# Turning the residual for the router instead of the normalised rows, in a two-layer decoder trunk

## The chip, the cores and the metric

The kernel runs on one core of a Trainium2 chip. The time is that of one execution on the device, in microseconds. The core has five engines that run side by side and meet at semaphores: PE (TensorE) multiplies, DVE (VectorE) and ACT (ScalarE) work elementwise, POOL (GpSimd) does elementwise work that has time, SP issues the loads. PE writes only to PSUM, which has eight banks of 512 float32 columns in 128 partitions.

## The reference, cut to what matters

Two layers over 256 rows of 1024 float32. Each layer:

```
p   = h @ w_in[l]
mix = concat(attention(p), gating(p), conv_module(p)) @ w_out[l]
h   = layer_norm(alpha * h + mix, ln_mix_g[l], ln_mix_b[l])
h   = layer_norm(alpha * h + moe(h), ln_ffn_g[l], ln_ffn_b[l])

moe(h):
  scores = sigmoid(h @ w_router)                    # 16 experts in 4 groups
  best group by the sum of its two best biased scores, best two experts in it
  gates  = the two scores over their sum
  out    = sum over experts of gates[:, e] * ((silu(h @ w_gate[e]) * (h @ w_up[e])) @ w_down[e])
```

The place of the change is the second half: the sum `alpha * h + mix`, its norm, the router's product with `w_router`, and the start of the experts. A norm with mean m, inverse deviation r, gain g and shift b in front of a product W can be drawn apart: `((x - m) * r * g + b) @ W = r * (x @ (g * W) - m * sum(g * W)) + b @ W`.

## The kernel before

The 256 rows are two blocks of 128 (`b` = 0, 1). Weights come through a ring of nine slots of 2 MB; SP issues a load as soon as the slot's last reader has counted up `used`. Of a layer's 55 units the first seven belong to the projections, the other 48 to the experts: eight pairs of experts, six units each. Every engine's instruction stream is written out by hand and runs in that order; a wait stops all that is queued behind it on its engine.

Where the sums must be exact beyond one pass of the multiplier, a float32 operand is split into a high piece (ACT rounds it to the fast format) and a low piece (DVE subtracts the high one from the original). The output projection does that with `w_out`: 16 chunks of the weight, a ring of `SPLITS` = 4 buffers, and for each chunk and block three matmuls (`product`). The first 12 chunks take both blocks in turn; the last four are done for block 0 and then for block 1, so that block 0's sum is complete earlier (`proj_pe`).

Behind the projection, for each block: DVE adds the second half of the sum to `alpha * h` (`residual`), takes statistics, and writes the normalised rows to `normal` (`norm_center`), for which POOL has raised the variance to -1/2. PE turns these rows (`turn`: eight transposes, into two banks), ACT and DVE copy one half each to `xT` (`half_turned`), PE multiplies them by the router's weights in four strips of 32 partitions (`w_rt_gain`, already times the gain), ACT copies the strips with the shift's part as bias (`strips_out`), and a small matmul folds the four strips into logits. ACT takes the exponential for the sigmoid, DVE does the ranking (`routing`), and PE counts by matmuls on the mask which slot each row takes. DVE makes the pick matrices from the slots (`picks`), and PE gathers the rows: a matmul of the pieces `n_hi` and `n_lo` of the normalised rows with the picks, chunk by chunk of 128 columns, with ACT evicting each chunk with gain and shift to `xe`. The first expert pair's gate and up matmuls follow, the other four chunks of the gather between them.

At four places PE runs dummy matmuls (`keep_clock`): six after block 0's transposes (`KEEP_MIX`), 18 while DVE ranks, six while DVE makes the picks.

`normal_high` on ACT stands before the copies of each block's turned rows, `normal_low` on DVE around its copies. PE waits for both pieces of both blocks before the gather. POOL starts gain and shift on `h` when the picks are made.

The order on PE, shortened:

```
for b in range(TB):
    pe.wait_ge(norm_ready, 2 * TB * l + TB + b + 1)
    turn(normal, b)
    if b == 0:
        keep_clock(2, KEEP_MIX)
    wait_xT(l, b)
    ...
```

Of the kernel before, what the change touches and what calls it, by code (L numbers as in the profile page):

```python
# [17 lines left out]
P = 128  # L18
# [45 lines left out]
KEEP_START, KEEP_MIX, KEEP_ROUTER, KEEP_SLOTS, KEEP_TURN = 18, 6, 18, 6, 18  # L64
# [4 lines left out]
TR = TURNED + TB  # L69
# [5 lines left out]
SPLITS = 4  # L75
# [25 lines left out]
def trunk(nc, x, ln_in_g, ln_in_b, w_in, w_out, sg_ln_g, sg_ln_b, sg_w, sg_b, conv_w, conv_b,  # L101
          conv_ln_g, conv_ln_b, ln_mix_g, ln_mix_b, w_router, router_bias, w_gate, w_up, w_down,
          ln_ffn_g, ln_ffn_b, table, out):
    with ExitStack() as ctx:
# [3 lines left out]
        def sem(name):  # L108
# [34 lines left out]
        shift_logits = sb("shift_logits", [DEPTH])  # L143
# [53 lines left out]
                                           offset=area_a_at + i * 4096 if i < 3 else area_b_at + 8192)  # L197
                   for i in range(SPLITS)]
# [52 lines left out]
        glu_ready = sem("glu_ready")  # L251
# [34 lines left out]
        strips_copied = sem("strips_copied")  # L286
        router_pe = sem("router_pe")
        router_exp = sem("router_exp")
# [22 lines left out]
        def moe_sems(name):  # L311
            return {k: sem(f"{name}_{k}") for k in (
                "pick", "pick_w", "gathered", "xe", "pick_t", "back", "slot_gate", "silu", "hid", "hid_t", "hidT",
                "down_half", "y_hi", "y_lo", "comb", "added", "stats", "renumber")}
# [3 lines left out]
        for l in range(DEPTH):  # L318
# [6 lines left out]
            o.s = moe_sems(f"more{l}")  # L325
            passes.append((m, o))
# [116 lines left out]
        def _(pe):  # L443
# [32 lines left out]
            def shift_strips():  # L476

                for n in range(DEPTH):
                    for c in range(KC):
                        q = c % 4 * STRIP  # L480
                        mm = pe.matmul(bank[5][q:q + STRIP, n:n + 1], w_rt[:, c, :], col_par[:, 2 * n + 1, 1, c:c + 1],
                                       start=c < 4, stop=c >= 4)
                mm.then_inc(shift_pe, 1)

            def wait_xT(l, b):

                pe.wait_ge(tr_act, TR * l + TURNED + b + 1)
                pe.wait_ge(tr_dve, TR * l + TURNED + b + 1)
# [49 lines left out]
            def experts(l, ps, pairs, rnd, it):  # L538
# [12 lines left out]
                def landed_unit(k):  # L551
# [3 lines left out]
                    return ring[:, at, :]  # L555

# [108 lines left out]
                gather(0, range(0, 4))  # L665
# [25 lines left out]
            def layer(l):  # L691
# [6 lines left out]
                for k in (2, 3, 0, 1):  # L698
# [4 lines left out]
                    for n in range(KC):  # L703
                        c = n // 2 + 4 * (n % 2)
                        if k == 2:
                            pe.wait_ge((tr_act, tr_dve)[n % 2], TR * l + 4 * (TB - 1) + n // 2 + 1)
# [883 lines left out]
```

## Time and profile before

| | |
|---|---|
| time, median of 3 runs | 691.44 us (691.26 to 691.76) |
| the profiled execution | 691.46 us, span 689.6 us |
| PE busy | 658.3 us, 95% of the span, 3105 matmul records |
| DVE, ACT, POOL busy | 321.0, 166.7, 71.2 us |
| loads and stores | 240.70 MB, mean 349 GB/s |

The span runs from the first to the last instruction; the time holds a little more on both sides. Busy shares are means over stages of different kinds: the mixer of the first layer ends at about 116 us and its experts run from 134 to about 345; the second layer's mixer ends at about 451 and its experts run from 469 on. A float32 matmul leaves two records in the strips, folds and experts. The ends of matmuls are modelled, so back-to-back rows of PE overlap a little.

### The profile page before, as it was taken

To read this page: it belongs to the slowest core of one execution; us is meant where nothing else is said; L and a number is where in the kernel's file an instruction comes from. 1 tells how busy PE (TensorE), PEld (TensorE's weight loads), DVE (VectorE), ACT (ScalarE), POOL (GpSimd) and SP (SyncE) were. 2 spreads that over 40 slices of the span, in tenths; PEclk is the share of its full clock that TensorE was granted. 3 is DMA by queue.
4 is the path that set the end of the run, shared out by engine and by line. 5 is a ranking of instruction groups with operands and counts; after the bars stand their busy time and mean duration, and the time that the engine had idled before them with its cause. 6 is when DMAs were issued, how large, how long until landed. Compare 5 with 4: busy or idle time off the path is not lost.

```text
span 689.6 us, 7631 instructions
## 1 busy us (share of the span) xinstructions
PE 658.3 (95%) x3105; PEld 339.1 (49%) x3105; DVE 321.0 (47%) x614; ACT 166.7 (24%) x324; POOL 71.2 (10%) x67
## 2 busy tenths in 40 slices
PE   8989999999999999998989999989999999999992
PEld 5854587543333553332478557855333436333331
DVE  6898877610321312320589978682220330320327
ACT  3511753231110221101153138424101114101100
POOL 3503100420000000000070040006000000000001
PEclk9999999999999999999999999999999999999997
DMA  8999936099999999999999973335999999999991
GB/s 286 366 390 414 387 124 244 1 360 397 428 431 428 426 429 427 429 423 419 401 382 395 419 314 123 122 123 208 363 420 428 431 426 429 426 428 429 416 407 66
DMA packets 39580, 240.70 MB, mean 349 GB/s; under 512 B 4524, under 2 KB 8948, under 8 KB 24180
## 3 DMA queue, kind: packets, MB, share of 16 engines
q1 hardware_dynamic: 36756, 236.49, 84.4%
q10 hardware_dynamic: 2784, 3.67, 1.5%
q8 instruction: 26, 0.43, 0.3%
q14 instruction: 14, 0.11, 0.0%
HBM read 239.10 MB, written 1.05 MB: 348 GB/s over the span
## 4 chain that ended last, share of the span: by engine, by line
PE 73%; DVE 11%; DMA 10%; ACT 2%; SPq 1%; issue 1%; POOL 0%; DVEq 0%; POOLq 0%; ACTq 0%
PE bank L591 22%; PE bank L624 10%; DMA ring<-in_w_up 8%; PE bank L495 8%; PE bank L509 6%; PE bank L569 5%; PE bank L606 5%; PE bank L660 4%; PE bank L639 4%; DVE mix L1470 4%; PE bank L707 2%; DMA ring<-in_w_in 2%; DVE in_lo L1236 2%; PE bank L614 1%; PE bank L779 1%
## 5 line engine op out<-in xcount | busy, mean ns | idle before, releaser
L591 PE MATMUL bank<-ring,xe 128*64 128x512 f32 x768 | 167.4, 593 | 0.0
L1397 DVE TENSOR_TENSOR area_b<-area_b,bank 128x512 f32<-128x512 f32 x16 | 11.0, 688 | 230.7 <-PE bank L591 166.6
L591 PEld LDWEIGHTS bank<-ring,xe 128*64 128x64 f32 x768 | 54.8, 137 | 108.3 <-issue 107.8
L624 PE MATMUL bank<-ring,area_b 128*64 128x512 f32 x384 | 85.0, 595 | 0.0
L1417 DVE SCALAR_TENSOR_TENSOR y_lo<-bank,slot_gate,y_hi 128x512 fp32r<-128x512 f32 x32 | 24.0, 750 | 87.7 <-ACT y_hi L984 87.7
L1085 POOL TENSOR_TENSOR rstd<-var_eps,half_neg 128x1 f32<-128x1 f32 x18 | 11.8, 661 | 510.1 <-DVE var_eps L1184 510.1
L606 PE MATMUL bank<-ring,xe 128*64 128x512 f32 x256 | 57.0, 595 | 3.4 <-DMA ring<-in_w_up 2.6
L495 PE MATMUL bank<-ring,xT_area 128*128 128x512 f32 x128 | 55.9, 592 | 0.0
L624 PEld LDWEIGHTS bank<-ring,area_b 128*64 128x64 f32 x384 | 26.5, 137 | 50.0 <-issue 50.0
L1470 DVE SCALAR_TENSOR_TENSOR mix<-mix,tapsT 128x256 f32<-128x256 f32 x120 | 49.8, 476 | 0.0
L984 ACT ACTIVATE y_hi<-bank,slot_gate 128x512 fp32r<-128x512 f32 x32 | 22.0, 687 | 98.4 <-PE bank L624 70.7
L1380 DVE TENSOR_TENSOR h<-h,bank 128x512 f32<-128x512 f32 x64 | 41.1, 678 | 1.7 <-PE bank L660 1.7
L509 PE MATMUL bank<-w_split,x_hi 128*128 128x512 f32 x128 | 39.7, 391 | 0.2
L974 ACT ACTIVATE area_b<-bank 128x256 f32<-128x256 f32 x16 | 6.2, 385 | 132.4 <-PE bank L577 132.4
L495 PEld LDWEIGHTS bank<-ring,xT_area 128*128 128x128 f32 x128 | 23.9, 190 | 27.7 <-issue 27.7
L606 PEld LDWEIGHTS bank<-ring,xe 128*64 128x64 f32 x256 | 17.7, 137 | 39.9 <-issue 33.0
L962 ACT ACTIVATE xe<-bank,col_par 128x512 f32<-128x512 f32 x32 | 24.9, 779 | 44.8 <-PE bank L569 44.8
L971 ACT ACTIVATE area_b<-bank 128x512 f32<-128x512 f32 x16 | 9.6, 597 | 90.9 <-PE bank L591 67.5
L660 PE MATMUL bank<-y_hi,back 128*128 128x512 f32 x64 | 29.1, 455 | 1.9 <-DVE y_lo L1417 1.9
L639 PE MATMUL bank<-ring,area_b 128*64 128x512 f32 x128 | 28.3, 595 | 1.6 <-DVE area_b L1403 1.6
L569 PE MATMUL bank<-pick,n_hi 128*128 128x512 f32 x64 | 29.8, 466 | 0.0
L707 PE MATMUL bank<-xT_area,ring 128*128 128x256 f32 x128 | 28.1, 380 | 1.2 <-ACT xT_area L890 1.2
(173 smaller groups left out, 857.7 us busy)
## 6 DMA issues: line engine op xcount, KB each, us to landing
ring<-in_w_gate SPq DMA_DIRECT2D x32, 2048.0 KB, 19.9
ring<-in_w_up SPq DMA_DIRECT2D x32, 2048.0 KB, 20.6
ring<-in_w_down SPq DMA_DIRECT2D x32, 2048.0 KB, 20.7
ring<-in_w_in SPq DMA_DIRECT2D x9, 2048.0 KB, 17.9
ring<-in_w_out SPq DMA_DIRECT2D x4, 2048.0 KB, 20.2
ring<-in_w_in SPq DMA_DIRECT2D x2, 1024.0 KB, 7.7
h<-in_x SPq DMA_DIRECT2D x2, 512.0 KB, 4.0
ln_par<-in_ln_mix_g ACTq DMA_DIRECT2D x2, 512.0 KB, 17.0
```

The lines of the kernel that those rows point to most:

```text
L495: mm = pe.matmul(dst[:, :], xT[:, c, b * P:(b + 1) * P], w[:, c, :], start=c == 0, stop=c == KC - 1)
L509: mm = pe.matmul(bank[4 + 2 * b + n][:, :], x[:, k0, b * P:(b + 1) * P], w[:, part, :], start=k0 == 0 and k == 0, stop=k0 == KC - 1 and k ...
L569: mm = pe.matmul(bank[c % 2][:, :], part[:, b, c::KC], pick[:, b, :], start=b == 0 and part is n_hi, stop=b == TB - 1 and part is n_lo)
L591: mm = pe.matmul(bank[2 + m][e * SLOTS:(e + 1) * SLOTS, :], xe[:, k, at + e * SLOTS:at + (e + 1) * SLOTS], w[e][:, k * DE:(k + 1) * DE], s ...
L606: mm = pe.matmul(bank[2 + u % 2][e * SLOTS:(e + 1) * SLOTS, :], xe[:, k, at + e * SLOTS:at + (e + 1) * SLOTS], w[:, e, c, :], start=k == 0 ...
L624: mm = pe.matmul(bank[5 + n][e * SLOTS:(e + 1) * SLOTS, :], hidT[:, k, e * SLOTS:(e + 1) * SLOTS], w[e][:, k * D + n * BANK:k * D + (n + 1 ...
L639: mm = pe.matmul(bank[5 + n][e * SLOTS:(e + 1) * SLOTS, :], hidT[:, k, e * SLOTS:(e + 1) * SLOTS], w[:, e, c, n * BANK:(n + 1) * BANK], st ...
L660: mm = pe.matmul(bank[banks[k]][:, :], back[:, b, :], part[:, n * BANK:(n + 1) * BANK], start=part is y_hi, stop=part is y_lo)
L707: mm = pe.matmul(bank[4 + k // 2][:, (k % 2) * SEQ:(k % 2 + 1) * SEQ], w[:, c, k * P:(k + 1) * P], xT[:, c, :], start=n == 0, stop=n == KC ...
L962: act.activation(xe[:, c, :], bank[c % 2][:, :], ACT.Identity, scale=col_par[:, 2 * l + 1, 0, c:c + 1], bias=col_par[:, 2 * l + 1, 1, c:c ...
L1380: dve.tensor_tensor(a, a, bank[banks[k]][:, :], ALU.add).then_inc(s["added"], 1)
L1470: ins = dve.scalar_tensor_tensor(out=conv[:, cb, :], in0=src, scalar=tap, in1=conv[:, cb, :], op0=ALU.mult, op1=ALU.add)
```

## The change

The projection has six split buffers, the last two in the memory that later holds `n_lo`; the last six chunks run block by block.

PE turns `h`, the residual before the norm, as soon as `residual` has written it. ACT copies both halves of block 0 and one of block 1, DVE one of block 1. The strips of both blocks follow both turns; ACT copies them without bias. In the first layer, `sum_strips` and `sum_rows` make for both layers the sums of the router's weights times gain and times shift, spread over all partitions (`router_rows`). `router_scores` on DVE then turns the folded product x of a row into `(m * sum - x) * r - shift`, the negated logit, of which ACT takes the exponential. The six dummy matmuls of `KEEP_MIX` are gone.

`normal_high` stands behind that exponential, `normal_low` behind the picks. The first gather of each layer, `first_gather`, takes four chunks into four banks at once, first all high pieces of both blocks, then all low ones, and waits for each piece by itself. POOL starts gain and shift when the low pieces are written.

The diff, with counters, names of semaphores and the wait of the convolution's input left out:

```diff
-KEEP_START, KEEP_MIX, KEEP_ROUTER, KEEP_SLOTS, KEEP_TURN = 18, 6, 18, 6, 18
+KEEP_START, KEEP_ROUTER, KEEP_SLOTS, KEEP_TURN = 18, 18, 6, 18
+GATHER_BANKS = (0, 1, 4, 6)
...
-SPLITS = 4
+SPLITS = 6
+SPLITS_AHEAD = 3
...
-                                   offset=area_a_at + i * 4096 if i < 3 else area_b_at + 8192)
-           for i in range(SPLITS)]
+                                   offset=at)
+           for i, at in enumerate([area_a_at + 4096 * i for i in range(3)] +
+                                  [area_b_at + 8192, uv_at + 8192, uv_at + 12288])]
...
-    def shift_strips():
+    def sum_strips():
...
-                mm = pe.matmul(bank[5][q:q + STRIP, n:n + 1], w_rt[:, c, :], col_par[:, 2 * n + 1, 1, c:c + 1],
+                mm = pe.matmul(bank[5][q:q + STRIP, 2 * n:2 * n + 2], w_rt[:, c, :], col_par[:, 2 * n + 1, :, c],
...
+    def sum_rows():
+        pe.wait_ge(shift_copied, 1)
+        for n in range(DEPTH):
+            for i in range(2):
+                at = (2 * n + i) * EXPERTS
+                mm = pe.matmul(bank[7][:, at:at + EXPERTS], strip_sums[:, n, i:i + 1].to_broadcast([P, P]), fold,
+                               start=True, stop=True)
+        mm.then_inc(shift_pe, 1)
...
+        def first_gather(l):
+            for part, ready in ((n_hi, n_hi_ready), (n_lo, n_lo_ready)):
+                for b in range(TB):
+                    nth_group("pick", 0, b + 1, TB)
+                    pe.wait_ge(ready, TB * l + b + 1)
+                    for c, at in enumerate(GATHER_BANKS):
+                        mm = pe.matmul(bank[at][:, :], part[:, b, c::KC], pick[:, b, :],
+                                       start=b == 0 and part is n_hi, stop=b == TB - 1 and part is n_lo)
+                        if b == TB - 1 and part is n_lo:
+                            mm.then_inc(s["gathered"], 1)
...
-        gather(0, range(0, 4))
+        if ps.main:
+            first_gather(l)
+        else:
+            gather(0, range(0, 4))
...
-            pe.wait_ge(norm_ready, 2 * TB * l + TB + b + 1)
-            turn(normal, b)
+            pe.wait_ge(residual_ready, 2 * TB * l + TB + b + 1)
+            turn(h, b)
...
-                shift_strips()
-            if b == 0:
-                keep_clock(2, KEEP_MIX)
+                sum_strips()
+        for b in range(TB):
...
+        if l == 0:
+            sum_rows()
...
-            mm = pe.matmul(bank[5][:, 64 + b * EXPERTS:64 + (b + 1) * EXPERTS], part_logits[:, b, :], fold,
-                           start=True, stop=True)
-        mm.then_inc(router_pe, 1)
-        keep_clock(7, KEEP_ROUTER)
+            pe.matmul(bank[(5, 4)[b]][:, 64:64 + EXPERTS], part_logits[:, b, :], fold,
+                      start=True, stop=True).then_inc(router_pe, 1)
+        keep_clock(2, KEEP_ROUTER)
...
-        pe.wait_ge(n_lo_ready, TB * (l + 1))
...
-    def half_turned(l, b):
+    def half_turned(l, b, half):
...
-        act.wait_ge(tr_pe, 4 * (3 * l + 2) + 2 * b + 1)
-        act.activation(xT[:, 0:4, b * P:(b + 1) * P], bank[2 * b][:, :].rearrange("p (c t) -> p c t", c=4),
-                       ACT.Copy).then_inc(tr_act, 1)
+        act.wait_ge(tr_pe, 4 * (3 * l + 2) + 2 * b + half + 1)
+        act.activation(xT[:, 4 * half:4 * half + 4, b * P:(b + 1) * P],
+                       bank[2 * b + half][:, :].rearrange("p (c t) -> p c t", c=4), ACT.Copy).then_inc(tr_act, 1)
...
-        act.activation(part_logits[:, b, :], bank[4 + 2 * b][:, 0:P], ACT.Identity,
-                       bias=shift_logits[:, l:l + 1]).then_inc(strips_copied, 1)
+        act.activation(part_logits[:, b, :], bank[4 + 2 * b][:, 0:P], ACT.Copy).then_inc(strips_copied, 1)
...
-                act.activation(xe[:, c, :], bank[c % 2][:, :], ACT.Identity,
+                at = GATHER_BANKS[c] if ps.main and g == 0 and c < 4 else c % 2
+                act.activation(xe[:, c, :], bank[at][:, :], ACT.Identity,
...
-        normal_high(l, 0)
-        half_turned(l, 0)
+        half_turned(l, 0, 0)
+        half_turned(l, 0, 1)
...
-            act.activation(shift_logits[:, :], bank[5][:, 0:DEPTH], ACT.Copy).then_inc(shift_copied, 1)
-            act.wait_ge(shift_copied, 1)
+            act.activation(strip_sums[:, :, :], bank[5][:, 0:2 * DEPTH].rearrange("p (l i) -> p l i", l=DEPTH),
+                           ACT.Copy).then_inc(shift_copied, 1)
+        half_turned(l, 1, 0)
...
-        normal_high(l, 1)
-        half_turned(l, 1)
...
-        act.wait_ge(router_pe, l + 1)
-        act.activation(rt_e[:, :, :], bank[5][:, 64:64 + TB * EXPERTS].rearrange("p (b e) -> p b e", b=TB),
-                       ACT.Exp, scale=-1.0).then_inc(router_exp, 1)
+        if l == 0:
+            act.wait_ge(shift_pe, 2)
+            act.activation(router_rows[:, :, :, :],
+                           bank[7][:, 0:2 * DEPTH * EXPERTS].rearrange("p (l i e) -> p l i e", l=DEPTH, i=2),
+                           ACT.Copy).then_inc(shift_copied, 1)
+        act.wait_ge(score_in, TB * (l + 1))
+        act.activation(rt_e[:, :, :], rt_e[:, :, :], ACT.Exp).then_inc(router_exp, 1)
+        normal_high(l, 0)
+        normal_high(l, 1)
...
-        pool.wait_ge(main_sems["pick"], TB * (ITERS * l + 1))
+        pool.wait_ge(n_lo_ready, TB * (l + 1))
...
-        step(dve.scalar_tensor_tensor(out=half, in0=half, scalar=ALPHA, in1=bank[4 + 2 * b + n][:, :],
-                                      op0=ALU.mult, op1=ALU.add))
+        dve.scalar_tensor_tensor(out=half, in0=half, scalar=ALPHA, in1=bank[4 + 2 * b + n][:, :],
+                                 op0=ALU.mult, op1=ALU.add).then_inc(residual_ready, 1)
+        dve.wait_ge(residual_ready, 2 * TB * l + TB * n + b + 1)
...
+    def router_scores(l, b, i):
+        z = rt_e[:, b, :]
+        dve.wait_ge(router_pe, TB * l + b + 1)
+        step(dve.scalar_tensor_tensor(out=z, in0=router_rows[:, l, 0, :], scalar=mv[:, b, 0:1],
+                                      in1=bank[(5, 4)[b]][:, 64:64 + EXPERTS],
+                                      op0=ALU.mult, op1=ALU.subtract))
+        dve.scalar_tensor_tensor(out=z, in0=z, scalar=rstd[:, i:i + 1], in1=router_rows[:, l, 1, :],
+                                 op0=ALU.mult, op1=ALU.subtract).then_inc(score_in, 1)
...
+            normal_low(l, 0)
+            normal_low(l, 1)
...
-        for b in range(TB):
-            if b == 0:
-                dve.wait_ge(proj_pe, l + 1)
-            else:
-                dve.wait_ge(chunk_used, 2 * KC * (l + 1))
-            step(residual(l, b, 1))
-            i = norm_variance(b, 2)
-            if b == TB - 1:
-                half_turned(l, 0)
-            norm_center(i, h[:, b, :], b)
-        normal_low(l, 0)
+        dve.wait_ge(proj_pe, l + 1)
+        step(residual(l, 0, 1))
+        i0 = norm_variance(0, 2)
+        norm_center(i0, h[:, 0, :], 0)
+        dve.wait_ge(chunk_used, 2 * KC * (l + 1))
+        step(residual(l, 1, 1))
+        i1 = norm_variance(1, 2)
...
-        normal_low(l, 1)
+        norm_center(i1, h[:, 1, :], 1)
+        if l == 0:
+            dve.wait_ge(shift_copied, 2)
+        router_scores(l, 0, i0)
+        router_scores(l, 1, i1)
```

## Rows read from the trace of the kernel before

**Rows 1.** Stretches: us, busy per engine, granted clock, DMA share, GB/s.

```profile
...
455.00:459.00 4.00, 2.83 (x45) 2.09 (x34) 3.39 (x4) 2.17 (x4) 0.00 (x0) 1.00 0.02 4
463.00:469.00 6.00, 5.97 (x27) 4.75 (x27) 5.40 (x11) 2.33 (x3) 3.83 (x2) 1.00 0.00 0
488.00:640.00 152.00, 150.73 (x687) 60.55 (x686) 34.60 (x60) 20.92 (x38) 0.00 (x0) 1.00 1.00 424
682.00:689.00 7.00, 0.00 (x0) 0.00 (x0) 5.07 (x5) 0.00 (x0) 1.58 (x2) 0.50 0.39 150
...
```

**Rows 2.** Waits, 290 to 345 us: in total, times, longest us.

```profile
...
PEld bank L606 <- DMA ring<-in_w_up: 2.2, 1, 2.2
...
```

**Rows 3.** Chain that ended last, 445 to 500 us: start, us, what.

```profile
...
444.99 3.87 PE bank L509 x17
...
455.49 1.17 PE bank L473 x8
456.69 0.70 DVE xT_area L1210
...
457.52 0.68 PE bank L832 x16
458.22 0.38 ACT area_a L932
...
458.64 0.41 PE bank L837 x2
459.07 0.21 ACT area_b L1064
459.30 0.20 DVE area_b L1291
...
463.03 0.18 PE bank L844
...
464.63 4.55 PE bank L569 x16
469.17 7.02 PE bank L606 x32
...
```

**Rows 4.** PE in order of time, second layer: start, us, what, idle before.

```profile
...
451.17 0.39 PE L509 MATMUL bank<-w_split,x_lo 128*128 128x512 f32 x1
452.35 1.13 PE L473 MATMUL bank<-tab,mix 128*128 128x128 f32 x8 [0.79 <-DVE mix L1198]
453.32 1.46 PE L465 MATMUL bank<-ones_bf 128*128 128x512 bf16 x6
...
458.89 4.04 PE L465 MATMUL bank<-ones_bf 128*128 128x512 bf16 x18
...
468.77 0.41 PE L569 MATMUL bank<-pick,n_lo 128*128 128x512 f32 x1
...
```

**Rows 5.** PE in order of time, first layer.

```profile
...
115.55 0.39 PE L509 MATMUL bank<-w_split,x_lo 128*128 128x512 f32 x1
...
117.80 0.43 PE L481 MATMUL bank<-col_par,w_rt_gain 128*32 128x1 f32 x32
...
```

**Rows 6.** DVE in order of time, first layer.

```profile
...
123.98 0.18 DVE L1291 TENSOR_SCALAR area_b<-area_b 128x32 f32<-128x32 f32 x1 [0.82 <-ACT area_b L1064]
...
```

**Rows 7.** ACT in order of time, second layer.

```profile
...
452.24 1.06 ACT L947 ACTIVATE n_hi<-mix 128x1024 fp32r<-128x1024 f32 x1 [5.45 <-DVE mix L1198]
453.20 0.58 ACT L926 ACTIVATE xT_area<-bank 128x512 f32<-128x512 f32 x1
...
465.99 0.78 ACT L962 ACTIVATE xe<-bank,col_par 128x512 f32<-128x512 f32 x1 [6.72 <-PE bank L569]
...
```

**Rows 8.** DVE in order of time, second layer.

```profile
...
444.68 1.48 DVE L1243 TENSOR_TENSOR w_split<-ring,w_split 128x512 fp32r<-128x512 f32 x2
...
457.29 1.22 DVE L1342 TENSOR_TENSOR n_lo<-mix,n_hi 128x1024 fp32r<-128x1024 f32 x1
...
463.71 1.29 DVE L1360 TENSOR_TENSOR pick<-tab,slot 128x512 fp32r<-128x512 f32 x2
...
```

More of the change, by code:

```diff
@@ L142, in trunk @@
         w_rt = w_rt_gain[:, DEPTH - 1, :, :]
-        shift_logits = sb("shift_logits", [DEPTH])
+        strip_sums = sb("strip_sums", [DEPTH, 2])
+        router_rows = sb("router_rows", [DEPTH, 2, EXPERTS])
         r_bias = sb("r_bias", [EXPERTS])
@@ L250, in trunk @@
         conv_step = sem("conv_step")
-        glu_ready = sem("glu_ready")
         convT_pe = sem("convT_pe")
@@ L286, in trunk @@
         strips_copied = sem("strips_copied")
+        residual_ready = sem("residual_ready")
         router_pe = sem("router_pe")
+        score_in = sem("score_in")
         router_exp = sem("router_exp")
@@ L325, in trunk @@
             o.s = moe_sems(f"more{l}")
+            o.s["renumber"] = sem(f"more{l}_renumber")
             passes.append((m, o))
@@ L896, in in_x_high @@
                 for b in range(TB):
-                    act.wait_ge(tr_dve, TR * l + 4 * (b + 1))
-                    act.wait_ge(tr_act, TR * l + 4 * (b + 1))
+                    act.wait_ge(tr_dve, TR_DVE * l + 4 * (b + 1))
+                    act.wait_ge(tr_act, TR_ACT * l + 4 * (b + 1))
                     act.activation(xi_hi[:, :, b * P:(b + 1) * P], xT[:, :, b * P:(b + 1) * P], ACT.Copy)\
@@ L1045, in _ @@
                 act.wait_ge(probT_pe, 6 * (l + 1))
-                for i in range(SPLITS - 1):
+                for i in range(SPLITS_AHEAD):
                     w_high(l, i)
@@ L1049, in _ @@
                 act.wait_ge(tr_pe, 4 * (3 * l + 2))
-                for i in range(SPLITS - 1, 2 * KC):
+                for i in range(SPLITS_AHEAD, 2 * KC):
                     w_high(l, i)
-                normal_high(l, 0)
-                half_turned(l, 0)
+                half_turned(l, 0, 0)
+                half_turned(l, 0, 1)
                 if l == 0:
                     act.wait_ge(shift_pe, 1)
-                    act.activation(shift_logits[:, :], bank[5][:, 0:DEPTH], ACT.Copy).then_inc(shift_copied, 1)
-                    act.wait_ge(shift_copied, 1)
+                    act.activation(strip_sums[:, :, :], bank[5][:, 0:2 * DEPTH].rearrange("p (l i) -> p l i", l=DEPTH),
+                                   ACT.Copy).then_inc(shift_copied, 1)
+                half_turned(l, 1, 0)
                 strips_out(l, 0)
-                normal_high(l, 1)
-                half_turned(l, 1)
-                strips_out(l, 1)
-                act.wait_ge(router_pe, l + 1)
-                act.activation(rt_e[:, :, :], bank[5][:, 64:64 + TB * EXPERTS].rearrange("p (b e) -> p b e", b=TB),
-                               ACT.Exp, scale=-1.0).then_inc(router_exp, 1)
+                strips_out(l, 1)
+                if l == 0:
[6 more added lines that the diff above has]
+                normal_high(l, 0)
+                normal_high(l, 1)
                 main, more = passes[l]
@@ L1452, in _ @@
                 dve.wait_ge(h_ready, 2 * TB * l + TB)
-                dve.tensor_tensor(glu[:, :, PAD:PAD + SEQ], bank[4][:, :].rearrange("p (c t) -> p c t", c=CB),
-                                  conv_sig, ALU.mult).then_inc(glu_ready, 1)
-                dve.wait_ge(glu_ready, l + 1)
+                step(dve.tensor_tensor(glu[:, :, PAD:PAD + SEQ], bank[4][:, :].rearrange("p (c t) -> p c t", c=CB),
+                                       conv_sig, ALU.mult))
                 dve.wait_ge(pads_ready, l + 1)
@@ L1519, in _ @@
                     dve.tensor_copy(probT[:, g, :], bank[(g + 6) % 8][:, :]).then_inc(probT_dve, 1)
-                for i in range(SPLITS - 1):
+                for i in range(SPLITS_AHEAD):
                     w_low(l, i)
                 x_low(l)
-                for i in range(SPLITS - 1, 2 * KC):
+                for i in range(SPLITS_AHEAD, 2 * KC):
                     w_low(l, i)
```

11 lines of the change are left out of this document (6 added, 5 removed).

## The prediction

> **What bounds the kernel now.** I read the stretches first: how busy each engine and the DMA engines were, and which clock TensorE had. In the routing stretch of the second layer (the layers are counted from one here) the DMA engines carry 4 GB/s and then nothing at all, while they carry 424 GB/s through the expert pairs behind it [rows 1]. The ring is full by then, and a load waits until the first pair's matmuls free a slot. So the stream of expert weights starts when that pair starts, and a microsecond taken out ahead of it starts both the PE work and the stream a microsecond earlier. The table of waits says that the stream matters to the end as well: in the last pair PE waits up to 2.2 us for a load of w_up [rows 2]. Time saved on PE inside the pairs would be lost to that wait; time saved ahead of the first pair is not.
>
> Next I read the chain that ended last, in the second layer, from the last product of the output projection to the first expert matmul [rows 3]. The last product starts at 451.17 [rows 4] and the first instruction of the routing arithmetic on DVE at 459.30: 8.13 us. From there it is 3.73 us to the first matmul on the routing mask (463.03), and 9.87 us to the first expert matmul (469.17). In the first layer the former distance is 123.98 - 115.55 = 8.43 us [rows 5, 6]. The reader is to see in rows 4 that PE does no product work in these 8 us: after the products it idles 0.79 us for the normalised rows, turns one block, runs six dummy matmuls, and later waits for DVE.
>
> **The projection's order.** With six split buffers the last six chunks, no longer four, run block by block. A product starts every 0.23 us (17 in 3.87) [rows 3], so block 0 has its sum two chunks of three products, 1.36 us, earlier, and DVE does its residual, statistics and centring under block 1's last products, not behind them. The price: DVE still splits chunks 13 and 14 from 444.68 on, in 1.48 us for the two [rows 8]; with the new order PE wants chunk 13 at about the time when its split ends. I count 0.14 us of delay for the last product; the bounds are 0 and 0.7, a whole subtraction. All later times are counted from the start of the last product, t = 0.
>
> **Turning the residual.** Second layer, new order. PE turns block 0 at t = 0.23 with no wait, since the residual is long there. The second block of eight transposes can start 0.97 us behind the first (452.35 to 453.32) [rows 4], at 1.20. DVE begins block 1's second half when the last product is out, at 0.39 + 0.04 = 0.43, and needs 0.70, as a 512-wide copy from PSUM does [rows 3], so the residual is ready at 1.17: just in time. Turn of block 1, 1.17, to 2.37. DVE's copy of half of it, 0.04 + 0.70, to 3.11, and 0.13 to the strips, as between 457.39 and 457.52, 3.24. From the strips to the end of the second fold the old rows hold 459.07 - 457.52 = 1.55 [rows 3]: 4.79. Off the path: three ACT copies of 0.58 [rows 7] lie under the second turn and DVE's copy; the centring of block 1 lies under the strips. The two copies to n_hi, 1.06 each, leave the queue ahead of the strips' copies and run behind the exponential; they end 2.1 us after it, 3 us before the gather wants them. Without that room they would cost their 1.06.
>
> **Mean and deviation on the logits.** Two DVE operations per block on 128x16. Block 0's lie in front of block 1's fold or beside it. For block 1's two the trace has no such row; the bounds are 0 for one of them (it can overlap its neighbour) and 0.70 each, a 512-wide one. I take 0.22 each, by the 0.20 of the first routing operation, 32 wide, and a hand-over [rows 3], so 0.44, then the exponential with its hand-over, 0.23 (459.07 to 459.30). The routing starts at t = 5.46. Gain in the second layer: 8.13 - 5.46 - 0.14 = 2.53 us.
>
> **First layer's extra.** Here the sums for the correction are made too. The 32 small matmuls between the turns took 0.43, and still stand between them: about 0.36 on the path. New are four matmuls behind the strips, an ACT copy and a wait of DVE for it, which holds back block 0's scores as well. A row for these matmuls doesn't exist; the bounds are 0 (they begin while ACT still copies the strips, 0.38) and 0.41 each, a whole fold [rows 3]. I take 0.12 each, nearer to the eight transposes in 0.97 than to a fold with its drain, so 0.5, about 0.35 of it beyond what the copy hides with the drain counted; and block 0's operations, 0.1 by now beside block 1's, no longer hide. In sum 0.36 + 0.35 + 0.1, so 0.8 us more than in the second layer, t = 6.26: ACT's short copy to the rows runs beside the second fold. Gain: 8.43 - 6.26 - 0.14 = 2.03 us. By the bounds it is 1.1 (four whole folds, less what is counted) to 2.4.
>
> **Dummy matmuls.** The six after the first turn (1.46) go. They were beside the wait for block 1's normalised rows, so by themselves they give nothing. The 18 before the mask take 4.04 us [rows 4]; they start about 0.2 after the last fold begins, 0.8 us before the routing, and the mask comes 3.73 after the routing starts: they end 0.5 us early and delay nothing. Their spare is thus 0.5 us.
>
> **The first gather.** The picks start 4.41 us after the routing starts (463.71) and the gather 5.33 (464.63); neither moves against it. DVE now makes the low pieces behind the picks, 1.22 each [rows 8]: 463.71 + 1.29 = 465.00, then 466.2 and 467.4 in the old clock. At their old mean spacing of 0.28 us (15 steps from 464.63 to 468.77) the eight high matmuls run to 466.8, so block 0's low piece is there, and block 1's is wanted at 467.9 and ready at 467.4: 0.5 us of room, 0.2 if the matmuls come faster. The four chunks now finish together, in four banks, and no matmul waits for an eviction: I put the last start 0.3 us before the old 468.77, an estimate: four waits for evictions go, and the mean spacing falls from 0.28 towards the 0.23 of the products. Against that the first expert matmul, which followed the last start by 0.40, now waits for the first eviction: its chunk is complete three matmuls before the end, and it takes 0.78 [rows 7], so some 0.5 behind the last start. Both together put the first expert matmul 0.1 to 0.2 us earlier; I take 0.1, with bounds of 0.2 later and 0.2 earlier. The three evictions that follow come 0.78 apart while the first unit takes its weights chunk by chunk at 0.88 (four chunks in half of 7 us), so they hide. The gates and weighted picks move 2.4 us back on DVE, and POOL's gain and shift as far. The weighted picks are wanted behind the whole first gate and up stage, which is over 18 us behind the gather's end (469.17 plus two of 7 and one gather of 4.5), so this costs nothing.
>
> **The sum.** Second layer 2.53 + 0.1, first layer 2.03 + 0.1: 4.76 us. The profiled execution took 691.46 us, 689.6 of it the span; 691.46 - 4.8 = 686.7. The median of the runs shown, 691.44, is the same within 0.02.
>
> **Rivals.** First, the clock falls: the slower end. Between the last product and the 18 dummies some 4.5 us are left with only transposes, strips and folds, and the six dummies that stood there are gone. If TensorE drops to 1.2 GHz there, the 18 dummies take twice 4.04, 8.08 us, and end 3.5 us behind the mask; that outweighs 2.6 and makes each layer 0.9 to 1.0 us slower: 693.4, and more if the gather is still at the low level. It decides as soon as the dummies are late by more than 2.6 us. Against it: from 455 to 459 the engine ran 2.83 of 4.00 us with no dummies and kept 1.00; the only fall that I see is at the end, 0.50 at 682 to 689, where PE had no instruction [rows 1]. I give it 0.04.
>
> The Trainium skill (TensorE: Matmul & The Clock Gate, Part 1) says that the throttled state is the default and activity lifts it, so the engine must be kept busy. By that rule taken strictly the sum would be the 693.4 of this rival; the row of 455 to 459 speaks for the milder reading here.
>
> Second, the low pieces or the evictions come in line. If DVE's subtractions are held up by POOL or by their order, and take 2.2 us more before block 1's, or if the first unit waits for all four evictions (3 x 0.78 = 2.3), each layer loses 2.2 to 2.3 of its 2.4: 691.46 - 0.4 = 691.1, no change that can be told. For it: the room is only 0.2 to 0.5 us. Against: POOL starts behind the pieces, and the unit takes one chunk at a time. 0.05.
>
> Third, half the gain: the new queue orders meet more hand-overs than I count (ACT's copies of the first block, scores in two steps with a wait each, the projection late by 0.5), 1.2 us a layer: 689.0. 0.12.
>
> Fourth, the stream of weights gives the time back: it runs from other slots than I think, and the last pair waits for it longer. Then PE's wait in the last pair grows by what is gained, 691.4. Against it stands the idle DMA from 463 to 469 [rows 1]. 0.03.
>
> **From these to the numbers.** The forecast, 686.7 (by its own bounds 685.0 to 688.0), has 0.76, the third rival next. The range reaches from its low end to the third rival: 684.9 to 689.1. What a measurement can tell here is 0.2%, 1.4 us: faster is under 690.1, which takes the forecast and the third rival 0.88; the same 0.08, the second and fourth; slower 0.04, the first.
>
> **What would show it.** Right: in the second layer the first transpose follows the last product at once, the routing starts 5.3 to 5.8 us behind it, the mask's matmuls come 3.7 behind that, the clock stays 1.00 and PE idles a little before the mask, and the last pair's wait for w_up stays near 2 us. Wrong: a clock under 1.00 between the products and the gather; a low-piece matmul of the gather waiting for DVE; a first expert matmul more than 10.1 us behind the routing; or the wait for w_up growing by 2 us.

## The result and the profile after

The changed kernel takes 688.76 us (median of 5 runs, 687.99 to 688.85), the kernel before 691.76 in the same series (691.26 to 692.89). The ratio is 0.995, 95% interval 0.9937 to 0.9962: a gain of 2.6 to 4.4 us. Forecast were 4.8 us and 686.7; the time lies in the range, the gain is smaller than forecast. The profiled execution took 688.78 us with a span of 687.0, after 691.46 and 689.6.

The chain of the second layer, kernel after (start, us, what), answers to [rows 3]:

```profile
...
450.78 1.96 PE bank L479 x16
...
452.76 0.70 DVE xT_area L1246
...
454.25 0.34 PE bank L870 x2
...
454.61 0.24 DVE area_b L1380
...
455.60 0.24 ACT area_b L1099
...
455.86 0.19 DVE area_b L1328
...
464.64 0.79 ACT xe L993
...
```

PE in order of time there (start, us, what, idle before in brackets), answering to [rows 4]:

```profile
...
450.38 0.40 PE L526 MATMUL bank<-w_split,x_lo 128*128 128x512 f32 x1
450.62 2.11 PE L479 MATMUL bank<-tab,h 128*128 128x128 f32 x16
...
453.60 0.65 PE L863 MATMUL bank<-xT_area,w_rt_gain 128*32 128x128 f32 x16 [0.30 <-DVE xT_area L1246]
...
454.88 4.04 PE L471 MATMUL bank<-ones_bf 128*128 128x512 bf16 x18
459.59 0.18 PE L876 MATMUL bank<-mask_row,before_bf 128*128 128x16 bf16 x1 [0.67 <-DVE mask_row L1352]
...
463.21 2.11 PE L581 MATMUL bank<-pick,n_lo 128*128 128x512 f32 x8
465.56 6.66 PE L635 MATMUL bank<-ring,xe 128*64 128x512 f32 x30 [0.23 <-ACT xe L993]
...
```

The last product starts at 450.38, and 16 transposes follow it without a gap, where 0.79 us of idling and six dummies stood. The routing starts 5.48 us behind the last product (8.13 before), the first expert matmul 15.18 us behind it (17.94 before, 469.11 - 451.17 by PE's own order of time). The low pieces (463.21) wait for nothing. PE's only waits on this way are 0.30 us for DVE's copy of a half of block 1, 0.67 for the mask and 0.23 for the first eviction.

The first layer in order of time, PE, answering to [rows 5]:

```profile
...
115.87 0.40 PE L526 MATMUL bank<-w_split,x_lo 128*128 128x512 f32 x1
...
117.08 0.43 PE L487 MATMUL bank<-col_par,w_rt_gain 128*32 128x2 f32 x32
...
120.06 1.06 PE L497 MATMUL bank<-tab,strip_sums 128*128 128x16 f32 x8
120.98 0.60 PE L870 MATMUL bank<-tab,area_a 128*128 128x16 f32 x4
...
```

and DVE, answering to [rows 6]:

```profile
...
121.47 0.23 DVE L1380 SCALAR_TENSOR_TENSOR area_b<-router_rows,mv,bank 128x16 f32<-128x16 f32 x1 [1.41 <-ACT router_rows L1095]
...
122.68 0.18 DVE L1328 TENSOR_SCALAR area_b<-area_b 128x32 f32<-128x32 f32 x1 [0.30 <-ACT area_b L1099]
...
```

Here the routing starts 6.81 us behind the last product (8.43 before): the strips' sums at 117.08 take 0.43 us, the eight matmul records at 120.06 are the four matmuls of the rows' sums, and DVE's first score comes only when they are copied.

What was gained ahead of the pairs: second layer 17.94 - 15.18 = 2.76, less 0.14 by which the last product is later in its projection (21.81 us behind the first product, 21.67 before), 2.62 us; first layer, from first product to first expert matmul, 39.91 to 38.38, 1.53 us. Together 4.15 us. Of that the span shows 2.6. The rest went at the end of each layer, in the waits for the weights. Three such rows of the first layer, kernel after (the last w_up's matmuls are the third):

```profile
...
295.78 7.09 PE L620 MATMUL bank<-ring,xe 128*64 128x512 f32 x32 [0.22 <-DMA ring<-in_w_up]
...
320.39 3.65 PE L635 MATMUL bank<-ring,xe 128*64 128x512 f32 x16 [0.64 <-DMA ring<-in_w_gate]
...
325.36 3.65 PE L635 MATMUL bank<-ring,xe 128*64 128x512 f32 x16 [1.31 <-DMA ring<-in_w_up]
...
```

and those of the kernel before, which has no wait like the first:

```profile
...
321.30 3.65 PE L606 MATMUL bank<-ring,xe 128*64 128x512 f32 x16 [0.54 <-DMA ring<-in_w_gate]
...
326.28 3.65 PE L606 MATMUL bank<-ring,xe 128*64 128x512 f32 x16 [1.32 <-DMA ring<-in_w_up]
...
```

The last w_up's matmuls start 193.0 us behind the first expert matmul at 132.36, where they started 192.5 behind 133.76 before: 0.5 us given back. In the second layer it is 193.1 against 192.1, so 0.95. The wait for the last w_up itself is the same in both kernels, 1.3 us; what is new lies ahead of it, in a wait for w_up in the last pair but one (0.22 us, 0.26 in the second layer, none before) and in a longer one for the last w_gate (0.64 for 0.54, 0.69 for 0.19). With 0.13 us by which the first projection started later in this execution: 4.15 - 0.48 - 0.95 - 0.13 = 2.6. The experiments had to tell whether the stream does that each time.

### The profile page after: what moved, and what is told of

It reads as the page before. It is cut to its first block, busy times and chain, and to the rows that moved or that the text cites. A ratio compares the mean times of both kernels' runs of the same rounds, so it can differ in the third digit from the quotient of the medians.

```text
span 687.0 us, 7636 instructions
## 1 busy us (share of the span) xinstructions
PE 656.0 (95%) x3101; PEld 340.2 (50%) x3101; DVE 318.3 (46%) x620; ACT 166.3 (24%) x327; POOL 71.0 (10%) x67
## 4 chain that ended last, share of the span: by engine, by line
PE 74%; DVE 11%; DMA 10%; ACT 2%; SPq 1%; issue 1%; DVEq 0%; POOL 0%
PE bank L620 22%; PE bank L653 10%; DMA ring<-in_w_up 9%; PE bank L512 8%; PE bank L526 6%; PE bank L635 5%; PE bank L689 4%; PE bank L668 4%; DVE mix L1518 4%; PE bank L598 4%; PE bank L739 2%; DMA ring<-in_w_in 2%; DVE in_lo L1272 2%; PE bank L643 1%; PE bank L581 1%
## 5 line engine op out<-in xcount | busy, mean ns | idle before, releaser
L620 PEld LDWEIGHTS bank<-ring,xe 128*64 128x64 f32 x768 | 55.5, 137 | 108.6 <-issue 108.1
L635 PEld LDWEIGHTS bank<-ring,xe 128*64 128x64 f32 x256 | 18.5, 137 | 40.2 <-issue 30.7
L544 PE MATMUL bank<-in_hi,xi_hi 128*128 128x512 f32 x64 | 26.1, 408 | 3.2 <-DVE in_lo L1272 3.2
```

The source lines that it names most:

```text
L544: mm = pe.matmul(bank[2 * n + b][:, :], x[:, c, b * P:(b + 1) * P], w, start=c == 0 and k == 0, stop=c == KC - 1 and k == 2)
L620: mm = pe.matmul(bank[2 + m][e * SLOTS:(e + 1) * SLOTS, :], xe[:, k, at + e * SLOTS:at + (e + 1) * SLOTS], w[e][:, k * DE:(k + 1) * DE], s ...
L635: mm = pe.matmul(bank[2 + u % 2][e * SLOTS:(e + 1) * SLOTS, :], xe[:, k, at + e * SLOTS:at + (e + 1) * SLOTS], w[:, e, c, :], start=k == 0 ...
```

## The experiments

All times are medians, on one chip per series, with the kernel before run alongside (692.66 us for the first four, 692.39 for the next four, 692.33 for the last two). Distances are from the profiles, first / second layer, in us.

| kernel | time | ratio to before, 95% | last product to routing | routing to first expert matmul | that to the last w_up |
|---|---|---|---|---|---|
| before (forecast's profile) | 691.76 | | 8.43 / 8.13 | 9.78 / 9.81 | 192.5 / 192.1 |
| changed | 688.76 | 0.9950 (0.9937 to 0.9962) | 6.81 / 5.48 | 9.68 / 9.70 | 193.0 / 193.1 |
| e1 changed again | 688.47 | 0.9942 (0.9928 to 0.9955) | 6.81 / 5.47 | 9.71 / 9.72 | 193.0 / 192.7 |
| e2 sums early | 687.07 | 0.9919 (0.9906 to 0.9933) | 5.52 / 5.47 | 9.70 / 9.72 | 192.6 / 193.0 |
| e3 old gather | 696.97 | 1.0059 (1.0045 to 1.0073) | 6.80 / 5.47 | 13.83 / 13.71 | 192.9 / 193.3 |
| e4 four buffers | 688.66 | 0.9946 (0.9932 to 0.9959) | 6.91 / 5.98 | 9.72 / 9.72 | 193.1 / 192.5 |
| e5 before again | 692.39 | 1.0004 (0.9995 to 1.0013) | 8.42 / 8.14 | 9.80 / 9.80 | 192.6 / 192.5 |
| e6 before, light | 689.88 | 0.9966 (0.9953 to 0.9978) | 8.42 / 8.14 | 9.78 / 9.80 | 192.7 / 190.2 |
| e7 changed, light | 685.82 | 0.9905 (0.9890 to 0.9919) | 6.80 / 5.47 | 9.72 / 9.71 | 192.9 / 190.2 |
| e8 norm first | 695.67 | 1.0045 (1.0032 to 1.0058) | 9.90 / 9.15 | 9.73 / 9.71 | 192.9 / 193.1 |
| e9 no dummies | 691.32 | 0.9989 (0.9979 to 0.9998) | 6.81 / 5.47 | 10.92 / 10.81 | 193.2 / 192.8 |
| e10 POOL at the picks | 693.39 | 1.0018 (1.0003 to 1.0032) | 6.81 / 5.48 | 11.88 / 11.88 | 193.1 / 194.2 |

**e1: the changed kernel again.** No edit.

> The changed kernel once more, nothing edited. Two theories of why 4.1 us gained ahead of the expert pairs (1.5 in the first layer, 2.6 in the second, by the profiles) became 3.0 us of time. S: the stream of weights takes a part back each time; then the last w_up of each layer starts its matmuls 193.0 us behind the first expert matmul again (193.0 and 193.1 in the profile of the changed kernel, 192.5 and 192.1 in that of the kernel before), within 0.1, and the time is 3.0 us under the kernel before. N: this distance scatters from execution to execution by up to 1 us whatever the kernel; then it comes out anywhere from 192.1 to 193.1, and the time is 3.0 to 4.1 us under the kernel before.

The time is 4.2 us under the kernel before, 0.1 more than N allows, and the distance is 193.0 in the first layer and 192.7 in the second. S wanted 192.9 or more in both, and 3.0 us of time: this run speaks for N.

**e2: the sums early.** The two calls leave the router and go into the input projection of the first layer, with ACT's two copies behind them:

```diff
                 for i in range(IN_CHUNKS):
+                    if l == 0 and i == KC:
+                        pe.wait_ge(small_in, 16 * 3)
+                        sum_strips()
+                    if l == 0 and i == KC + 4:
+                        sum_rows()
...
-                    if b == 0 and l == 0:
-                        sum_strips()
...
-                if l == 0:
-                    sum_rows()
```

> The matmuls and copies that make the sums for the correction (sum_strips, sum_rows) moved from the router of the first layer into its input projection, where PE waits for DVE. My theory of the first layer: these sums cost 0.36 + 0.99 us on the path there. The routing should start 5.4 to 5.6 us behind the last product in both layers (it is 6.81 in the first now), so 1.3 us gained ahead of the first layer's pairs; in time 1.3 us under the changed kernel, or 0.7 to 0.9 if the stream of weights takes a part back (S). Rival: PE is on the path in the input projection too; then the mixer's second half starts up to 1.4 us later and nothing is gained.

PE, first layer of this kernel:

```profile
...
36.90 0.43 PE L487 MATMUL bank<-col_par,w_rt_gain 128*32 128x2 f32 x32
...
43.30 0.96 PE L497 MATMUL bank<-tab,strip_sums 128*128 128x16 f32 x8
...
131.01 3.23 PE L635 MATMUL bank<-ring,xe 128*64 128x512 f32 x14 [0.24 <-ACT xe L996]
...
```

The sums take 0.43 and 0.96 us where PE has slack: the first product still starts at 93.91 (93.98 in the changed kernel), the routing 5.52 us behind the last, the first expert matmul at 131.01, not 132.36. The time is 1.4 us under e1, as expected if the stream takes nothing back, and the two sets of runs don't meet (686.10 to 687.46 against 687.82 to 689.04). The rival falls. This is the fastest whole version of the study: 5.6 us under the kernel before.

**e3: the old gather.**

```diff
                 if ps.main:
-                    first_gather(l)
-                else:
-                    gather(0, range(0, 4))
+                    pe.wait_ge(n_lo_ready, TB * (l + 1))
+                gather(0, range(0, 4))
```

> Only the first gather undone: high and low pieces in turn, chunk by chunk, in two banks, behind a wait for both low pieces, which DVE still makes behind the picks. My theory: the order of the pieces is what lets the low pieces stand behind the picks. The gather then starts with the second low piece, 2.7 us later than now, and its end comes about 4.5 us behind that: the first expert matmul 2.6 to 2.8 us later in each layer, the time 4.5 to 5.6 us above the changed kernel, at or above the kernel before. Rival: the gather is short of room anyway and PE finds other work, then under 1 us.

4.1 us a layer, not 2.7. Two views of this kernel say why. PE in the gather, in order of time:

```profile
...
130.65 0.60 PE L598 MATMUL bank<-pick,n_hi 128*128 128x512 f32 x1 [2.75 <-DVE n_lo L1388]
...
131.89 0.63 PE L598 MATMUL bank<-pick,n_lo 128*128 128x512 f32 x1
132.32 0.63 PE L598 MATMUL bank<-pick,n_hi 128*128 128x512 f32 x1
...
135.83 0.41 PE L598 MATMUL bank<-pick,n_hi 128*128 128x512 f32 x1
136.07 0.40 PE L598 MATMUL bank<-pick,n_lo 128*128 128x512 f32 x1
...
```

and stretches of 2 us there (length; busy time of PE, PEld, DVE, ACT and POOL; granted clock, DMA share, GB/s):

```profile
...
130.00:132.00 2.00, 1.35 (x4) 1.24 (x5) 1.90 (x6) 0.00 (x0) 1.37 (x1) 0.79 0.00 0
132.00:134.00 2.00, 2.00 (x6) 1.59 (x5) 1.97 (x3) 0.78 (x1) 1.92 (x2) 0.50 0.00 0
134.00:136.00 2.00, 2.00 (x8) 1.85 (x7) 1.75 (x1) 1.35 (x2) 2.00 (x2) 0.86 0.00 0
136.00:138.00 2.00, 2.00 (x10) 0.79 (x11) 0.00 (x0) 0.99 (x2) 1.98 (x1) 1.00 0.00 0
...
```

The wait of 2.75 us is as expected; behind it the clock is at 0.50, the lower level, and the matmuls start 0.43 us apart until it is back, 0.24 afterwards. The same gather took 4.48 us from its first matmul to the first expert matmul in the kernel before (464.63 to 469.11), and 5.75 here (130.65 to 136.40). So the order of the pieces is worth 8.5 us once the low pieces stand behind the picks, and by these rows about 1.3 of each layer's 4.1 us, nearly a third, is the clock.

**e4: four split buffers.**

```diff
-SPLITS = 6
+SPLITS = 4
```

> Only the six split buffers undone: four, so the last four chunks run block by block. My theory: block 0's sum is 1.36 us later, DVE's centring of block 0 again lies behind the last product and holds back block 1's residual; the second turn starts 0.4 to 0.5 us later behind the last product, which itself is 0.14 to 0.19 us earlier: 0.3 us a layer, 0.6 in the time, hardly to be told. Rival: the second buffer pair is what made the gain (over 1 us a layer).

Second layer: routing 0.51 us later behind the last product, which comes 0.11 earlier. First layer: 0.10 later, 0.21 earlier, perhaps because there the sums between the two turns cover DVE's lateness. In all 0.3 us, and 0.2 in the time, which is not told from nothing. The rival falls. My mechanism is seen in the second layer's profile, at half the size that I expected in all; the time cannot tell it.

**e5: the kernel before again.** No edit.

> The kernel before once more, nothing edited, for a second profile. In ten layers of five profiles of kernels with the changed order the last w_up starts its matmuls 192.5 to 193.3 us behind the first expert matmul, mean 192.9; the kernel before had 192.5 and 192.1. N (scatter of the stream): here 192.1 to 193.3, so the missing 0.5 to 1 us a layer was luck of one profile. S (the changed kernel's stream is slower): here 192.1 to 192.5 again.

192.6 and 192.5. Both theories allow the second, only N the first, and that by 0.06 us: the run does not decide between them.

**e6 and e7: lighter loads.** The same edit in the kernel before and the changed one: half of each load of the second layer's fourth and fifth pair is left out, so both kernels multiply in part by what the slots held and compute something else than the reference.

```diff
+                            m = UNIT // 2 if l == DEPTH - 1 and j in (3, 4) else UNIT
-                            sp.dma_start(ring[:, at, :], w).then_inc(ps.landed[at], 16)
+                            sp.dma_start(ring[:, at, 0:m], w[:, 0:m]).then_inc(ps.landed[at], 16)
```

> The kernel before with half of each load left out for the fourth and fifth pair of the second layer (PE multiplies by what the slots held; 12.6 MB less). The stream can then not be last in the second layer: the waits for w_gate and w_up in its last pair go, and the last w_up starts 190.7 to 191.0 us behind the first expert matmul. N and S both expect the kernel 1.3 to 2.1 us faster than whole.

> The changed kernel with the same loads halved. The last w_up in the second layer starts 190.7 to 191.0 us behind the first expert matmul, as in the kernel before treated alike. N: the time is 4.0 to 4.3 us under that kernel, 1.5 of it in the first layer and 2.6 in the second, and against the whole changed kernel it gains 1.9 to 2.3 us. S: the same difference to the light kernel before, but clearly more (by 0.7 us or more) than between the whole kernels of these runs.

PE's gate and up matmuls in the last pair of the second layer, changed and light:

```profile
...
645.39 13.90 PE L636 MATMUL bank<-ring,xe 128*64 128x512 f32 x64
...
```

and changed and whole, its first and its last group:

```profile
...
645.93 7.04 PE L635 MATMUL bank<-ring,xe 128*64 128x512 f32 x32
...
658.63 3.65 PE L635 MATMUL bank<-ring,xe 128*64 128x512 f32 x16 [1.32 <-DMA ring<-in_w_up]
...
```

In the light kernel the 64 gate and up records run in one piece; the last 16 start at 645.39 + 13.90 - 3.65 = 655.64, 190.2 us behind the first expert matmul, in both light kernels. That is 0.5 under what I expected, and the light kernels gain more than I expected: 2.5 us for the kernel before (1.3 to 2.1 expected), 2.65 for the changed one against e1 (1.9 to 2.3 expected). The difference of the two light kernels is 4.06 us, which is the 4.1 us gained ahead of the pairs. Between the whole kernels it was 3.0 us in the first series and 4.2 in the second, so S's 0.7 us more is found beside the one and not beside the other. The four runs of the light changed kernel lie between 685.76 and 685.88, the five of the light kernel before between 689.65 and 690.18, while whole kernels scatter over 0.9 to 1.8 us: much of the scatter seems to come with the second layer's waits for weights, on few runs.

**e8: the norm first.**

```diff
-                    pe.wait_ge(residual_ready, 2 * TB * l + TB + b + 1)
+                    pe.wait_ge(norm_ready, 2 * TB * l + TB + b + 1)
                     turn(h, b)
...
-                half_turned(l, 1)
                 norm_center(i1, h[:, 1, :], 1)
+                half_turned(l, 1)
```

> Only the early turn undone: PE waits for the normalised rows of a block before it turns the block's residual, and DVE centres block 1 before it copies. All else as changed. My theory: block 0's turn is not held up (its norm is done under block 1's last products); block 1's turn starts 3.8 us behind the last product instead of 1.2, so the routing 2.6 us later in each layer; the time 4.8 to 5.4 us above the changed kernel, at 693.5 or so, slower than the kernel before by about 1 us, for the scores come in addition. Rival: the gain came from the hidden copies and the later pieces (normal_high, normal_low out of the queues); then under 2 us lost in all.

The routing is 3.1 and 3.7 us later where I expected 2.6, the time 7.2 us above e1 where I expected 4.8 to 5.4. PE of this kernel in the first layer:

```profile
...
119.64 1.97 PE L479 MATMUL bank<-tab,h 128*128 128x128 f32 x8 [2.17 <-DVE mix L1234]
121.54 1.64 PE L863 MATMUL bank<-xT_area,w_rt_gain 128*32 128x128 f32 x32
...
```

and the stretches around its wait:

```profile
...
118.00:120.00 2.00, 0.36 (x2) 0.36 (x3) 0.92 (x2) 0.00 (x0) 0.55 (x1) 0.81 0.04 16
120.00:122.00 2.00, 2.00 (x20) 1.64 (x22) 0.35 (x1) 0.60 (x1) 0.00 (x0) 0.50 0.00 0
...
```

PE waits 2.17 us for the normalised block; then the clock is at 0.50, and eight transposes take 1.97 us, not 1.1. So a part of the loss is the clock, and e8 doesn't price the early turn alone: the six dummies that stood beside such a wait in the kernel before are missing here too. But the waits alone, 2.17 us and 2.53 in the second layer, come to 4.7 us, more than the 3.0 to 4.2 that the whole change gained. The rival falls. The early turn is the gain; with the scores and the late pieces and without it, this kernel is slower than the one before.

**e9: no dummies in front of the mask.**

```diff
-                keep_clock(2, KEEP_ROUTER)
```

> The changed kernel without the 18 dummy matmuls in front of the mask. PE then has no instruction for some 4.9 us (first layer 5.2). My theory, from the two runs in which a wait of 2.2 and 2.8 us was followed by a granted clock of 0.50: the clock falls to the lower level, the six dummies behind the mask take twice their 1.36 us and hold the gather back by up to 1.3 us, and the gather's 16 matmuls start 0.43 us apart instead of 0.25, as long as the level holds: the first expert matmul 2.5 to 4.3 us later, the time 5 to 8.6 us above the changed kernel. Rival: the work on both sides of the wait keeps the clock, and nothing changes (under 0.5 us).

PE of this kernel from the mask on, first layer:

```profile
...
126.31 0.20 PE L875 MATMUL bank<-mask_row,before_bf 128*128 128x16 bf16 x1 [4.83 <-DVE mask_row L1351]
...
126.47 2.72 PE L471 MATMUL bank<-ones_bf 128*128 128x512 bf16 x6
128.63 2.70 PE L581 MATMUL bank<-pick,n_hi 128*128 128x512 f32 x8
...
```

and the stretches there:

```profile
...
122.00:124.00 2.00, 0.00 (x0) 0.00 (x0) 1.53 (x8) 1.67 (x3) 0.00 (x0) 0.68 0.00 0
124.00:126.00 2.00, 0.00 (x0) 0.00 (x0) 1.79 (x9) 0.45 (x1) 0.00 (x0) 0.50 0.00 0
126.00:128.00 2.00, 1.69 (x9) 0.72 (x10) 1.46 (x6) 0.00 (x0) 0.00 (x0) 0.50 0.00 0
128.00:130.00 2.00, 2.00 (x7) 1.41 (x6) 2.00 (x3) 0.00 (x0) 0.00 (x0) 0.62 0.00 0
130.00:132.00 2.00, 2.00 (x10) 2.00 (x10) 1.90 (x6) 0.00 (x0) 1.34 (x1) 1.00 0.00 0
...
```

The clock falls as said while PE is idle for 4.83 us, and the six dummies take 2.7 us, not 1.5. But it is back within the high pieces of the gather, so 1.2 and 1.1 us a layer are lost and 2.9 in the time against e1, where I expected 2.5 or more a layer and 5 or more in the time.

**e10: POOL at the picks.**

```diff
-                pool.wait_ge(n_lo_ready, TB * (l + 1))
+                pool.wait_ge(main_sems["pick"], TB * (ITERS * l + 1))
```

> Only POOL's wait undone: it starts gain and shift when the picks are made, as in the kernel before, not when the low pieces are written. Theory 1: DVE's subtraction with two inputs in SBUF and POOL's multiplication exclude each other; the first low piece has begun by then, the second waits for POOL's 2.4 us and ends 1.4 to 1.6 us later; the gather's last four matmuls wait for it 0.9 to 1.2 us, the first expert matmul comes that much later in each layer, the time is 2 to 2.6 us above the changed kernel. Theory 2: they run side by side; nothing on the path changes, and POOL is done 2.4 us earlier. For what is open on the stream: if POOL's later start is what makes the last w_up 0.4 us later behind the first expert matmul (192.9 in the mean against 192.5 before), it comes at 192.5 here.

The first layer of the changed kernel, DVE's low pieces and POOL's first product:

```profile
...
128.28 2.35 DVE L1389 TENSOR_TENSOR n_lo<-mix,n_hi 128x1024 fp32r<-128x1024 f32 x2
...
130.71 2.38 POOL L1136 TENSOR_TENSOR h<-mix,ln_par 128x1024 f32<-128x1024 f32 x1 [11.94 <-DVE n_lo L1389]
...
```

The first layer of this kernel, DVE's low pieces:

```profile
...
128.36 4.54 DVE L1389 TENSOR_TENSOR n_lo<-mix,n_hi 128x1024 fp32r<-128x1024 f32 x2
...
```

POOL's first product:

```profile
...
128.52 3.30 POOL L1136 TENSOR_TENSOR h<-mix,ln_par 128x1024 f32<-128x1024 f32 x1 [9.69 <-DVE pick L1407]
...
```

and the last matmuls of PE's gather:

```profile
...
133.05 1.33 PE L581 MATMUL bank<-pick,n_lo 128*128 128x512 f32 x4 [1.80 <-DVE n_lo L1389]
...
```

Theory 1, with a larger price: the two low pieces take 4.54 us instead of 2.35, and POOL's first product 3.30 instead of 2.38, so POOL too seems to wait, until the first low piece is written. The gather's last four matmuls wait 1.80 us, and the first expert matmul comes 2.2 us later in each layer, where I expected 0.9 to 1.2. The time is 4.9 us above e1, where I expected 2 to 2.6, and scatters over 5 us (691.39 to 696.37), more than in any other run. The last w_up comes no earlier (193.1 and 194.2), so POOL's start is not what makes the stream late.

The Trainium skill (SBUF — State Buffer, Who interferes with whom) says that a DVE instruction with two inputs in SBUF contends with a GpSimd instruction that reads SBUF, and that this contention is an exclusive lock. These rows agree: 0.9 us more for POOL's product, 2.2 more for the pair of subtractions. The cost is avoided in the changed kernel by the wait that e10 undoes.

## Why the prediction was right, and where it was not

**Bound and place.** Right. Time taken out ahead of the first pair moved the stream too: loads are issued in the same distances behind the first expert matmul (in the first layer the first at 7.13 us before and 7.12 after, the last w_up's at 163.24 and 163.22), and e6 and e7 give 4.06 us of time for 4.1 us of profile.

**Projection.** 0.14 us of delay was said, 0.14 and 0.19 came. The buffers themselves are worth 0.3 us in e4's profile, which its time cannot tell from nothing.

**Early turn, scores.** The second layer's routing was put at t = 5.46 and starts at 5.48; the strips at 3.24 start at 3.22. Two errors in the rest cancel: the scores do not wait for the second fold, they start at t = 4.23, but all four operations lie on the path, 0.97 us, and not two with 0.44. So the size of that term was wrong, its place too, and the sum right by luck.

**The first layer's sums.** This is the first mis-sized term. I put them at 0.35 us on the path beside 0.36 for the strips; the routing was put at 6.26 and starts at 6.81. The four matmuls take 0.92 us from their start to the folds' (120.06 to 120.98), 0.23 each against my 0.12. The bounds I gave, 0 to 0.41 each, held it; the value I took leaned on the transposes. (By four whole folds the lower bound of that layer's gain is 0.9 us, not the 1.1 that I wrote.) e2 shows the whole price of the sums, 1.3 us against the 0.8 of my three terms.

**First gather.** Right: 0.1 us earlier a layer, no wait for the low pieces. The room that I gave (0.2 to 0.5 us) is confirmed by e10, where 2.2 us more for the low pieces cost 1.8 us of wait, so some 0.4 us was spare.

**Dummies and clock.** That the six could go cost nothing that the rows show: block 1's turn stands in their place. No run takes out or puts back the six alone. The 18 end 0.67 and 0.92 us early in the second and the first layer instead of 0.5, and the clock stays at 1.00 all the way (a granted clock of 1.00 in each stretch from the last product on, in the first layer too; the second):

```profile
...
450.60:455.00 4.40, 4.04 (x54) 3.25 (x53) 3.51 (x8) 2.21 (x5) 0.55 (x1) 1.00 0.49 205
455.00:459.00 4.00, 3.92 (x19) 1.56 (x16) 3.36 (x16) 2.12 (x3) 0.00 (x0) 1.00 0.00 0
459.00:465.60 6.60, 5.78 (x29) 4.67 (x30) 5.95 (x14) 0.96 (x2) 1.69 (x1) 1.00 0.00 0
...
```

The rival was not idle talk: e3, e8 and e9 show the fall, after waits of 2.75, 2.17 and 4.83 us in which PE had no instruction, and its price, 0.43 us for a step of 0.24. The Trainium skill (TensorE: Matmul & The Clock Gate, Part 1) has the throttled state as the default that activity lifts; e9 agrees, by the 0.50 behind its idle stretch, and so does the changed kernel, which holds 1.00 with transposes, strips and folds in a row.

**The stream.** This is the second term that failed, the fourth rival in a small measure: I put what the stream gives back at nothing, and it was 0.48 and 0.95 us in the profile. The sign that I had named could not show it, for the wait for the last w_up stayed as it was, 2.2 us in the table of waits, and the time went in waits ahead of it. In part that is scatter, as N has it: 192.5 to 193.3 over the kernels with the early turn or the late pieces (e10 apart), and single runs over 1 us. But five such layers of the kernel before with whole loads have 192.1 to 192.7, mean 192.5, and fifteen of the kernels made from the changed one a mean of 192.9. A wait for w_up in the last pair but one, 0.20 to 0.50 us, stands in seven of these fifteen and in none of those five. So 0.4 us a layer may be given back each time. None of the edits takes it away: not four buffers, not the old gather, not the norm first, not POOL's start. What makes it stays open; nothing here shows it.

**The sum.** 4.76 us was said for the path, 4.15 came (0.6 short, nearly all of it the sums), and the time shows 3.0 in the first series and 4.2 in the second. The mechanism is as forecast. In the profiled executions, 4.76 less 0.6 for the sums, 1.43 for the stream and 0.13 for the later start of the first projection is the 2.6 of the spans.

## What to carry to other kernels

A product with a normalised operand need not wait for the norm: multiply the raw rows and put mean and deviation on the small result, and the whole norm leaves the path; here that is worth more than the entire gain (e8). Constants that such a correction needs belong where PE waits for something else, not in the place that was just cleared. When a stream of loads starts with a stage, shorten what is ahead of that stage, and look at the end of the stream to see how much of it arrives.

## What was not expected of the hardware

A wait of PE can cost more than its length: behind 2.17 to 2.75 us without an instruction the granted clock stood at 0.50, the lower level, which by estimate added 0.5 to 1.4 us a layer to the wait itself (e3: 4.1 us where 2.7 was expected; e8: 3.1 and 3.7 where 2.6 was). And two instructions that exclude each other lose on both sides: POOL's product grew by 0.9 us and DVE's pair by 2.2.
